# Second-norm shift and scale computed as columns on VectorE inside the RWKV part

## What was changed

The four vectors behind the first norm no longer all go through TensorE. The eight groups with `sh2` and `sc2` are loaded transposed (kind "columns": 256 features on partitions in two halves, 1024 conditioning inputs along the free axis). VectorE multiplies each half by silu(c), spread to all partitions (`CROW`), and sums along the free axis into a column of `mod`: 16 operations, four in each head pair. The bias is added in one operation later. The tiles of `g1` and `g2` remain on TensorE. `FILL` loses 12 steps, and `POINTS` three in each head pair.

```
 def column_group():
     j = next(column_numbers)          # 12 .. 19
     g = group("columns", [(ada_t[256 * j:256 * (j + 1), :].reshape(2, P, D).transpose(1, 0, 2), 0, D)], 2, D)
     numbers[g] = j
...
 for h in range(HG):
     g = group("in", [(hg(1, h), 0, P), (hg(2, h), P, P)], KD, 256)
     tiles.append(("f", h, g, (0, P)))
-    one_mod()
     one_ada()
     tiles.append(("i", h, g, (P, 2 * P)))
-    one_mod()
     one_ada()
+    column_group()
     g = group("in", [(hg(0, h), 0, P), (hg(3, h), P, P)], KD, 256)
     tiles.append(("q", h, g, (0, P)))
     tiles.append(("o", h, g, (P, 2 * P)))
+    column_group()
     one_mod()
-    one_ada()
     gate((5, 4, 2, 3)[h])
-    one_mod()
-    one_ada()
...
+for n, g in enumerate(COLUMNS):
+    release[g] = ("columns_done", n + 1)
...
-POINTS = ([3, 2] + [2, 2] + [2, 1] * 4 + [1, 1, 2] + [1] * 5) * RW_TILES
+POINTS = ([2, 2] + [2, 1] * 4 + [1, 1] + [1, 1, 2] + [1] * 5) * RW_TILES
...
 # SyncE, with the loads
+sp.wait_ge(sem("mod_read"), len(OPEN_BLOCKS))
+sp.dma_start(CROW, a["c"].partition_broadcast(P)).then_inc(sem("ld_crow"), 16)
...
 # ScalarE, before the key norms
+act.wait_ge(sem("ld_crow"), 16)
+act.activation(SROW, CROW, ACT.Sigmoid).then_inc(sem("crow_read"), 1)
...
 # TensorE, tile kind "mod"
-if 12 <= n < 20:
-    for e, m, row in pair:
-        q = pe.matmul(o[:, 2 * e + m:2 * e + m + 1], row, ones[:, 0:1], start=True, stop=True)
...
 # VectorE, RWKV part
+def ada_columns(n):
+    g, m = COLUMNS[n // 2], n % 2
+    if m == 0:
+        dve.wait_ge(sem(landed[g][0]), landed[g][1])
+    w, c = by_k(g)[:, m, :], 2 * ada_no[g] + m
+    q = dve.tensor_tensor_reduce(w, w, CROW, 1.0, 0.0, mul, add, mod[:, c:c + 1])
+    if m:
+        q.then_inc(sem("columns_done"), 1)
+
+dve.wait_ge(sem("crow_read"), 1)
+link(dve.tensor_tensor(CROW, CROW, SROW, mul))
 for j in range(RW_TILES):
...
         q.then_inc(sem("t_added"), 1)
+        if j + 1 == RW_TILES and l in (1, 2):
+            ada_columns(4 * j + l - 1)
         if j + 1 == RW_TILES:
             rotary_angles(4 * l)
             rotary_angles(4 * l + 1)
+        elif l in (1, 2):
+            ada_columns(4 * j + l - 1)
...
     if j + 1 < RW_TILES:
         hats(j + 1)
-    else:
+    for n in (2, 3):
+        ada_columns(4 * j + n)
+    if j + 1 == RW_TILES:
...
 # VectorE, after the output projection
+link(dve.tensor_tensor(mod[:, 24:40], mod[:, 24:40], vec[:, 24:40], add))
 link(dve.tensor_scalar(mod[:, 32:40], mod[:, 32:40], 1.0, None, add))
```

More of the change, by code:

```diff
@@ L109, in plan @@
 def plan(a):
-    groups, tiles = [], []
+    groups, tiles, numbers = [], [], {}
     kt = lambda w: w.reshape(-1, P, w.shape[1]).transpose(1, 0, 2)
@@ L129, in halves_of_k, with column_group @@
         return g
+    row_numbers, column_numbers = iter((8, 9, 10, 11, 20, 21, 22, 23)), iter(range(12, 20))
+    ada_t = a["ada_w"][0].T
     def ada_group():
-        j = sum(k == "ada" for k, *_ in groups)
-        return group("ada", [(ada[:, :, 256 * j:256 * (j + 1)], 0, 256)], KD, 256)
+        j = next(row_numbers)
+        g = group("ada", [(ada[:, :, 256 * j:256 * (j + 1)], 0, 256)], KD, 256)
+        numbers[g] = j
+        return g
+    def column_group():
+        j = next(column_numbers)
+        g = group("columns", [(ada_t[256 * j:256 * (j + 1), :].reshape(2, P, D).transpose(1, 0, 2), 0, D)], 2, D)
+        numbers[g] = j
     for blk in OPEN_BLOCKS:
@@ L203, in plan @@
         group("down", [(down[:, 2 * t:2 * t + 2, :], 0, D)], 2, D)
-    return groups, tiles
+    return groups, tiles, numbers
 def packed(groups):
@@ L215, in packed, with trunk @@
     return v
-def trunk(nc, a, out, groups, tiles):
+def trunk(nc, a, out, groups, tiles, numbers):
     ctx = ExitStack()
@@ L289, in trunk @@
         crow = arena[:, 26, 0:2 * P].rearrange("p (a b) -> p a b", a=2)
-        sums = flat(outs[:, 4:12, :]).rearrange("p (n d) -> p n d", n=4)
+        sums = flat(outs[:, 8:12, :]).rearrange("p (n d) -> p n d", n=2)
+        CROW, SROW = flat(outs[:, 0:8, :]), flat(arena[:, 31:33, :])
         OPEN_SUMS = flat(outs[:, 4:12, :]).rearrange("p (n d) -> p n d", n=2)
@@ L372, in trunk @@
         unit_of = {i: u for u, i in enumerate(units)}
-        ada_no = {g: n for n, g in enumerate([g for g, x in enumerate(groups) if x[0] == "ada"])}
+        ada_no = {**{g: n for n, g in enumerate([g for g, x in enumerate(groups) if x[0] == "ada"][:8])}, **numbers}
+        COLUMNS = [g for g, x in enumerate(groups) if x[0] == "columns"]
         G_TAIL = next(t[2] for t in tiles if t[0] == "out")
@@ L644, in products @@
                     n = ada_no[arg]
-                    pair = [(e, m, sums[:, (n + e) % 4, P * m:P * (m + 1)]) for e in range(2) for m in range(2)]
-                    if 12 <= n < 20:
-                        for e, m, row in pair:
-                            q = pe.matmul(o[:, 2 * e + m:2 * e + m + 1], row, ones[:, 0:1], start=True, stop=True)
-                    else:
[L650 to L655, removed]
+                    pair = [(e, m, sums[:, (n + e) % 2, P * m:P * (m + 1)]) for e in range(2) for m in range(2)]
+                    for e in range(2):
+                        pe.matmul(o[OWN * e:OWN * (e + 1), 0:OWN_COLS], ones[:, 0:OWN], sums[:, (n + e) % 2, :], start=True, stop=True)
+                    for e, m, row in pair:
+                        x = 2 * e + m
+                        q = pe.matmul(o[STRIP * x:STRIP * (x + 1), OWN_COLS:COLS], ones[:, 0:STRIP], row, start=True, stop=True)
                 else:
@@ L1223, in read_out @@
                 if kind == "ada":
-                    act.activation(sums[:, ada_no[arg] % 4, :], b[:, 0:256], ACT.Copy).then_inc(sem(f"bank_free{i % 2}"), 1)
+                    act.activation(sums[:, ada_no[arg] % 2, :], b[:, 0:256], ACT.Copy).then_inc(sem(f"bank_free{i % 2}"), 1)
                     return
@@ L1550, in read_out @@
                     dve.wait_ge(sem("tile_ready"), i + 1)
[L1551 to L1556, removed]
+                    dve.wait_ge(sem("ld_gate_bias"), 192)
+                    dst = (G1 if n < 12 else G2)[:, n % 4 // 2, :]
+                    q = dve.tensor_tensor(dst, b[:, 0:COLS], dst, add)
                     q.then_inc(sem(f"bank_free{i % 2}"), 1)
@@ L2097 @@
         shared[name] = v.reshape(-1) if name in _FLAT else v
-    groups, tiles = plan({name: np.asarray(inputs[name]) for name in _PACKED})
+    groups, tiles, numbers = plan({name: np.asarray(inputs[name]) for name in _PACKED})
     shared["weights"] = packed(groups)
@@ L2113 @@
     out = nc.dram_tensor("out_y", (OWN, D), F32, kind="ExternalOutput").ap()
-    trunk(nc, aps, out, groups, tiles)
+    trunk(nc, aps, out, groups, tiles, numbers)
     r = run_bass_kernel_spmd(nc, cores, core_ids=list(range(CORES)))
```

## The computation

```
cond = silu(c)                                        # (1, 1024)
mod = (cond @ ada_w + ada_b).reshape(1, 6, 1024)      # ada_w is (1024, 6144)
sh1, sc1, g1, sh2, sc2, g2 = mod
h = rmsnorm(x) * (1 + sc1) + sh1
x = x + g1 * hybrid_mixer(h)        # RWKV-7, HGRN2 and latent attention, gated and projected
h = rmsnorm(x) * (1 + sc2) + sh2    # sh2, sc2: columns 3072 to 5119 of ada_w
x = x + g2 * conv_glu_ffn(h)
out = rmsnorm(x) * final_norm_w
```

## The kernel as it stood

| | |
|---|---|
| time, median of 3 (lowest, highest) | 547.01 us (545.77, 548.94) |
| the profiled execution: its time, its span | 545.25 us, 543.2 us |
| spans of the 8 cores | 533.1 to 543.2 us |
| granted TensorE clock, dies 0 and 1 | 0.983, 0.989 |
| busy: TensorE, VectorE, ScalarE | 492.7 us (91%), 276.2 us (51%), 172.2 us (32%) |
| chain that ended last | TensorE 70%, VectorE 12%, ScalarE 7%, DMA 5% |
| HBM read | 107.48 MB |

### Its profile

How to read it: one execution, slowest core, us unless ns; L and a number is a source line. 1 busy time by engine, 2 the same in 40 slices (tenths; PEclk the granted TensorE clock), 3 DMA queues, 4 the chain that set the end, 5 groups by cost and what they waited for, 6 DMA issues and landing times.

```text
span 543.2 us, 14976 instructions; the slowest of 8 cores (533.1 to 543.2 us)
## 1 busy us (share of the span) xinstructions
PE 492.7 (91%) x6712; PEld 348.0 (64%) x6712; DVE 276.2 (51%) x602; ACT 172.2 (32%) x309; POOL 46.6 (9%) x30
## 2 busy tenths in 40 slices
PE   0797999899998999899989988999799899999994
PEld 0446867677866786677667745767455566767662
DVE  0648585883653464335435652595855221554431
ACT  4364343313322342234322502244744111211110
POOL 0002440240003000300020002000200000000000
PEclk9999999999997999799999999999999999999998
DMA  8996732424257226722672258006839999999970
GB/s 226 335 346 246 196 132 84 148 80 157 80 202 265 80 80 232 236 80 81 203 266 80 95 201 324 4 1 136 282 154 310 328 336 343 338 342 335 325 296 19
DMA packets 24758, 108.70 MB, mean 200 GB/s; under 512 B 8540, under 2 KB 11126, under 8 KB 12535
## 3 DMA queue, kind: packets, MB, share of 16 engines
q1 hardware_dynamic: 23975, 105.52, 57.5%
q10 hardware_dynamic: 720, 2.23, 1.5%
HBM read 107.48 MB, written 0.26 MB: 198 GB/s over the span
## 4 chain that ended last, share of the span: by engine, by line
PE 70%; DVE 12%; ACT 7%; DMA 5%; issue 3%; SPq 1%; DVEq 0%; ACTq 0%
PE bank L684 12%; PE bank L629 7%; PE bank L689 7%; PE bank L631 5%; PE bank L630 5%; DMA wring<-in_weights 5%; PE bank L638 4%; PE bank L605 4%; PE bank L889 2%; PE bank L852 2%; PE bank L613 2%; PE bank L868 2%; PE bank L989 1%; PE bank L746 1%; SPq L498 1%
## 5 line engine op out<-in xcount | busy, mean ns | idle before, releaser
L629 PE MATMUL bank<-hhi,whi 128*128 128x512 f32 (+1 forms) x152 | 64.1, 421 | 8.3 <-DVEq L1706 4.0
L579 POOL TENSOR_TENSOR wlo<-wring,whi 128x1024 fp32r<-128x1024 f32 (+1 forms) x18 | 42.7, 2382 | 290.2 <-ACT whi L1204 290.2
L631 PE MATMUL bank<-hhi,wlo 128*128 128x512 f32 (+1 forms) x152 | 59.6, 392 | 0.0
L630 PE MATMUL bank<-hlo,whi 128*128 128x512 f32 (+1 forms) x152 | 59.5, 391 | 0.0
L684 PE MATMUL bank<-arena,late 128*64 128x256 f32 x352 | 41.4, 383 | 0.6 <-issue 0.6
L629 PEld LDWEIGHTS bank<-hhi,whi 128*128 128x128 f32 (+1 forms) x152 | 28.2, 185 | 15.9 <-DVEq L1706 4.6
L1204 ACT ACTIVATE whi<-wring 128x1024 fp32r<-128x1024 f32 (+1 forms) x19 | 19.2, 1031 | 56.3 <-PE bank L631 25.4
L684 PEld LDWEIGHTS bank<-arena,late 128*64 128x64 f32 x352 | 24.2, 137 | 13.8 <-issue 3.3
L631 PEld LDWEIGHTS bank<-hhi,wlo 128*128 128x128 f32 (+1 forms) x152 | 28.1, 185 | 6.8
L638 PE MATMUL bank<-hwin,wring 128*128 128x128 f32 (+1 forms) x240 | 31.0, 280 | 1.1 <-ACT arena L1237 1.1
L630 PEld LDWEIGHTS bank<-hlo,whi 128*128 128x128 f32 (+1 forms) x152 | 28.3, 186 | 4.8
(11 more groups left out here) (359 smaller groups left out, 896.6 us busy)
## 6 DMA issues: line engine op xcount, KB each, us to landing
wring<-in_weights SPq DMA_DIRECT2D x61, 1024.0 KB, 7.0
arena<-in_weights SPq DMA_DIRECT2D x34, 1024.0 KB, 21.1
arena<-in_x ACTq DMA_DIRECT2D x4, 512.0 KB, 7.7
wring<-in_weights SPq DMA_DIRECT2D x1, 768.0 KB, 7.0
gate<-in_ada_b SPq DMA_DIRECT2D x4, 128.0 KB, 7.6
arena<-in_mla_w_uq SPq DMA_DIRECT2D x2, 256.0 KB, 4.3
arena<-in_mla_w_ukv SPq DMA_DIRECT2D x2, 256.0 KB, 5.3
const<-in_const_f SPq DMA_DIRECT2D x1, 401.0 KB, 9.2
```

Of the source, the lines that this page charges most:

```text
L579: pool.tensor_tensor(split_part(wlo, u, i), by_k(g)[:, :, m0:m1], split_part(whi, u, i).bitcast(F32), ALU.subtract).then_inc(sem("w_lo"), 1)
L629: pe.matmul(o, hi[:, k, :], hhi[:, k, :], start=k == 0, stop=False)
L630: pe.matmul(o, hi[:, k, :], hlo[:, k, :], start=False, stop=False)
L631: q = pe.matmul(o, lo[:, k, :], hhi[:, k, :], start=False, stop=k == depth - 1)
```

## On the chip

Faster: a run takes 1.5% less time than it did.

The changed kernel takes 538.75 us, median of 4 runs (537.36 to 540.37), beside 547.98 us for the kernel before on the same chip (median of 4, 545.77 to 549.12). The ratio is 0.9851, 95% interval 0.9817 to 0.9884, so about 8.2 us less.

The account below looks back on a forecast made before the run. TensorE was taken to bound the four head pairs between 118 and 330 us. Removing 12.8 us there and giving back 8.5 us gains 4.3 us: 542.7 us, between 538.5 and 548.

Parts of the forecast that it names:

- TensorE work removed: Between 118 and 330 us, half the row-sum matmuls (8.6 us) and the column matmuls (4.2 us) leave: up to 12.8 us.
- thinner filler: In the four head pairs, fewer filler tiles between dependent steps expose some 1.5 us.
- reductions on VectorE: 16 reductions over the head pairs, 21.8 us in all, mostly in VectorE's waits; some time lost before state matrices.
- product of the conditioning row: One VectorE product at the start of the stretch, costing 1.2 us.
- The term for reductions in the first three pairs: Reductions in pairs of 2.7 us before the state matrices lose about 0.6 us in each of the first three.
- the reductions in it: Fourth head pair: 3 us lost before the state matrices, 1 us where rotary angles already stand.
- The weight ring moves the same bytes at nearly the same distance, so I expect nothing from it: Loading of weights through the ring: same bytes at nearly the same distance, no effect expected.
- The way to the other side: VectorE's waits are no slack, delays pass down the serial chain: 23 us against 12.8, near 557 us; slower had chance 0.11.

## Afterwards

### Why the prediction had the sign right and half the size

The forecast was 542.7 us, 4.3 us less, from TensorE work removed (12.8 us) minus what VectorE and thinner filler give back (8.5 us). Measured are 538.75 us and a gain of about 8.2 us (ratio 0.9851, interval 0.9817 to 0.9884), near the lower end of the forecast range of 538.5 to 548 us.

**The main cause: TensorE work that stood in line was removed, in an order of tiles and weights that let the rest close up.** Half of the row sums and the column products, 12.8 us by their busy time, left a stretch in which TensorE bounds the kernel. About 3.2 us of it lay in each of the second and third of the four head pairs, and these pairs fell by 3.1 and 2.7 us on the cores that ran at full clock (50.6 to 47.5 and 50.2 to 47.5 us), and by 9.8 us together at the median of the cores. Neither half of this did it alone. With the remaining row sums computed twice, 6.9 us of work put back in the new order, cores 0 to 3 of another chip took 541.6 us beside 541.9 for the kernel before. With the tiles of shift and scale taken off the kernel before, its weights left in the old order and nothing given to VectorE, the ratio was 0.998. Not quite all of the removed work had stood in line: two of the four tiles of column products lie just ahead of a wait for ScalarE, and with only one of their four products left the next product of the kernel before started no earlier, 1.27 us after the start of the tile in both cases.

**The sum came out for the wrong reasons.** By the least length of each pair over the cores, which leaves out most of the half clock, the kernel gained 4.2 us (209.9 to 205.7), almost the forecast 4.3. The terms behind it did not hold one by one:

| term, in us | forecast | least lengths |
|---|---|---|
| TensorE work removed | 12.8 | 12.8 (busy time) |
| reductions on VectorE | 1.8 in pairs 1 to 3, 4 in pair 4 | 0 in pairs 1 to 3, 2.9 in pair 4 |
| product of the conditioning row | 1.2 | 2.0 |
| removed work that does not come back (forecast as thin filler) | 1.5 | 3.7 |

The reductions are the difference to the run without them and the product the difference to the run without it (both on another chip), and the last term is what is left, not measured by itself. That errors of both signs met at 4.2 us was luck, and so was that the stops and half clock outside this sum moved the time down and not up.

**The term for reductions in the first three pairs was too large.** The forecast took 0.6 us for each, where two reductions stand before the state matrices. Without any of the 16 reductions these pairs have the same least lengths as with them (50.3, 47.5, 47.5 against 50.2, 47.5, 47.5 us), although the two take 2.6 us and VectorE had waited only 1.6 us there on average.

**The fourth pair: the reductions sized about right, the pair not.** The forecast had 4 us for the reductions in it, 3 before the state matrices and 1 beside the rotary angles. Leaving them out shortened it by 2.9 us at the least and 5.2 us at the median. But the pair as a whole lost: 59.2 to 60.5 us at the least, 59.9 to 63.2 at the median, though TensorE work had left it too. Even without reductions it fell only to 57.6. Its granted clock was 0.99 to 1.00 on every core before and is 0.92 to 0.97 in the changed kernel, behind stops of TensorE of 2.8 to 4.0 us. Moving the last two reductions behind the first state steps removed most of such a stop and almost no time: the median of the pair stayed at 63.1 us, since their weight buffer then came free later and TensorE waited on weights and on a gate tile read out late.

**The product of the conditioning row was mis-sized.** It was priced at 1.2 us and takes 2.51. Without it TensorE's wait at the start of the first pair fell from 2.7 to 0.7 us and the pair by 2.0 us. The row explains itself beside GpSimd's, both from the changed kernel (start, length):

```profile
118.71 2.38 POOL L592 TENSOR_TENSOR wlo<-wring,whi 128x1024 fp32r<-128x1024 f32 x1 [3.04 <-ACT whi L1212]
119.66 2.51 DVE L1787 TENSOR_TENSOR outs<-outs,arena 128x1024 f32<-128x1024 f32 x1 [0.25 <-DVE arena L1712]
```

GpSimd ends at 121.09 us, and the product 1.08 us later. The kernel before had the same at 113.2 us, where a 128x128 operation whose usual length is 0.29 us took 1.95 us and ended 0.14 us after GpSimd did:

```profile
112.61 2.40 POOL L579 TENSOR_TENSOR wlo<-wring,whi 128x1024 fp32r<-128x1024 f32 x1 [3.04 <-ACT whi L1204]
113.20 1.95 DVE L1684 TENSOR_TENSOR arena<-arena 128x128 f32<-128x128 f32 x1 [0.25 <-DVE arena L1705]
```

What matters is the second input in SBUF. Beside the next GpSimd product of the kernel before, which ends at 120.42 us, an operation with one input in PSUM ("bank") kept its length, and one of the same size with both inputs in SBUF did not:

```profile
118.99 0.69 DVE L1779 TENSOR_TENSOR arena<-bank,const 128x512 f32<-128x512 f32 x1 [0.25 <-DVE arena L1705]
119.71 1.26 DVE L1780 TENSOR_TENSOR arena<-arena,const 128x512 f32<-128x512 f32 x1
```

The Trainium skill, page "SBUF — State Buffer", section "Who interferes with whom", says that a VectorE instruction with two SBUF inputs contends with a GpSimd instruction that reads SBUF, and that the second to issue blocks until the first has finished. By that rule, these traces agree: in all three cases VectorE issued second, had two SBUF inputs, and ended only after GpSimd, by 1.08, 0.14 and 0.55 us. No run moved the product away from GpSimd's.

**The step that failed outright: "The weight ring moves the same bytes at nearly the same distance, so I expect nothing from it".** The bytes are nearly the same, but the order of the tiles is not. Before, ScalarE's wait for staged weights reached TensorE through the bank of the gate tile, 2.4 us on core 0 at the end of the second pair and 0.7 to 2.3 us on six others, and half clock followed near 220 us on six of eight cores: the median of that pair was 53.7 us against a least of 50.6. In the changed kernel neither is there and the cores take 47.5 to 47.8 us. So the second pair gained 6.2 us at the median for 3.2 us of work. Part of this was given away again by half clock behind the two new waits, at 124 us on four cores (52.9 against 50.2 us in the first pair) and near 309 us on all eight. How much the order matters, the kernel before shows with the same tiles off its list but its weights in the old order: the second pair at 48.2 us at its least, the first and fourth shorter than in the changed kernel, and the third 61.7 us at the median, with TensorE 10.7 us idle. Its four least lengths add up to 211.0 us, and to 202.9 us in the new order with the same products removed and no reductions (on another chip).

**The way to the other side** was that all 23 us of VectorE's work comes on, to 557 us. It did not: VectorE's waits were slack in three of four pairs, as leaving out all reductions shows.

**What stays open.** The two profiled executions differ by 4.9 us and the medians by about 9. The least lengths of the pairs give 4.2 us and their medians over the cores 5.3 us (215.4 to 210.1); the rest is waits and half clock, which differ from run to run and from core to core and set the slowest core. Their share in the 8.2 us was not measured by itself. That the bank of the gate tile is what freed TensorE in the second pair is read from the traces; no run changed the tile order alone. Why the same wait is followed by half clock on some cores and not on others is open too: with the row sums computed twice the 2.7 us wait stood on cores 0 to 5 of another chip and none of them fell behind it.

### What to carry to other kernels

Where TensorE bounds a stretch and other engines wait for it, the busy time of what is removed comes back almost fully, if the remaining fillers close up and their weights stay evenly spread; with the weights unevenly spread one stage of this kernel lost all of it again. Count what a thinned-out tile still costs: one product of eight that had run side by side took 0.62 of 1.07 us. Work put into another engine's waits can be free even where it is a little longer than the wait (2.6 us of reductions in waits of 1.6 us cost nothing), but not where TensorE already arrives at a wait for that engine, so look stage by stage, not at the mean. Check every new two-input VectorE operation against what GpSimd runs at that moment, and follow a buffer that an operation frees: moving the operation moves the load behind it.

### What the runs showed of the hardware

- A VectorE operation with two SBUF inputs that started behind a running GpSimd operation took 2.51 us and ended 1.08 us after it; one whose usual length is 0.29 us took 1.95 us. One with an input in PSUM kept its 0.69 us beside GpSimd.
- The fused multiply-and-sum over 128x1024 took 1.22 us, and the readout of its sum 0.083 us, less than the 0.14 us of the row maximum over PSUM.
- Eight row-sum products in four strips of 32 columns took 1.07 us together, one of them alone 0.62 us.
- TensorE standing still for 2.4 to 4 us was followed by half clock (0.51 to 0.53) in the next 7 us on the cores shown. Cores and runs differ: behind the same wait of 2.7 us at the start of the first pair it came on four of eight cores of the changed kernel and on none of cores 0 to 5 of another chip with the row sums computed twice.
